# A hybrid RG-LRU and SSD decoder layer on one core: gate products of 64 rows, with ScalarE moving the halves

**Trace summary.** One profiled execution on the slowest core, in us unless ns is written; L12 is line 12 of the kernel. 1 busy time (PEld: TensorE's weight loads), 2 busy tenths in 40 slices (PEclk: granted clock), 3 DMA queues, 4 the chain that ended last, 5 costly groups with the idle time before them and its releaser, 6 DMA issues.

```text
span 2293.0 us, 31925 instructions
## 1 busy us (share of the span) xinstructions
PE 2250.4 (98%) x14313; PEld 2192.8 (96%) x14313; DVE 1019.1 (44%) x795; ACT 449.8 (20%) x560; POOL 754.0 (33%) x418
## 2 busy tenths in 40 slices
PE   7999999999999999999999999999999999999997
PEld 7999999999999999988888999999999999999997
DVE  5422122311233557867778586773231123212236
ACT  4100000000002225554453440120000001000102
POOL 4333333333333223343544542323333333333340
PEclk9999999999999999999999999999999999999999
DMA  4111111111112322310110422111111111111112
GB/s 141 52 50 47 47 47 47 47 47 47 47 42 79 129 75 92 113 52 31 49 42 27 172 82 86 47 46 47 47 47 47 47 46 47 47 47 47 47 55 74
DMA packets 48311, 138.86 MB, mean 61 GB/s; under 512 B 7592, under 2 KB 16296, under 8 KB 48176
## 3 DMA queue, kind: packets, MB, share of 16 engines
q1 hardware_dynamic: 47024, 135.78, 18.6%
q10 hardware_dynamic: 1152, 1.05, 0.1%
HBM read 118.19 MB, written 18.79 MB: 60 GB/s over the span
## 4 chain that ended last, share of the span: by engine, by line
PE 88%; DVE 7%; DVEq 2%; issue 1%; ACT 1%; DMA 1%; SPq 0%; ACTq 0%
PE set L556 82%; PE set L779 1%; DVEq L1288 1%; DVE lru_conv L1154 1%; PE pair L681 1%; PE set L681 1%; PE pair L689 1%; DVEq L1252 0%; DVE x L1410 0%; DVE xbc L1258 0%; DVE e L1253 0%; PE set L576 0%; DVE power L1291 0%; DVEq L1256 0%; PE set L714 0%
## 5 line engine op out<-in xcount | busy, mean ns | idle before, releaser
L452 POOL TENSOR_SCALAR w_hi<-w_raw 128x1024 fp32r<-128x1024 f32 (+1 forms) x182 | 193.6, 1064 | 1432.2 <-PE set L556 1236.4
L556 PE MATMUL set<-x_hi,w_hi 128*128 128x344 f32 x2112 | 450.2, 322 | 12.4 <-DVE x_lo L1057 12.4
L454 POOL TENSOR_TENSOR w_lo<-w_raw,w_hi 128x1024 fp32r<-128x1024 f32 (+1 forms) x182 | 445.8, 2450 | 26.8
L556 PE MATMUL set<-x_lo,w_hi 128*128 128x344 f32 x2112 | 448.9, 321 | 0.0
L556 PE MATMUL set<-x_hi,w_lo 128*128 128x344 f32 x2112 | 446.8, 320 | 0.0
L556 PEld LDWEIGHTS set<-x_hi,w_hi 128*128 128x128 f32 x2112 | 356.7, 188 | 13.1 <-issue 10.4
L556 PEld LDWEIGHTS set<-x_lo,w_hi 128*128 128x128 f32 x2112 | 358.3, 189 | 0.0
L556 PEld LDWEIGHTS set<-x_hi,w_lo 128*128 128x128 f32 x2112 | 352.8, 188 | 0.0
L1053 DVE TENSOR_TENSOR up<-set,rstd 128x1032 f32<-128x1032 f32 x43 | 53.0, 1233 | 419.7 <-PE set L556 419.7
L556 PE MATMUL set<-u_hi,w_hi 128*128 128x344 f32 x864 | 198.9, 338 | 12.4 <-DVE gelu L1053 5.5
L556 PE MATMUL set<-h_hi,w_hi 128*128 128x344 f32 x948 | 201.2, 321 | 0.8 <-DVE h_lo L1077 0.8
(11 more groups left out here) (242 smaller groups left out, 2582.9 us busy)
## 6 DMA issues: line engine op xcount, KB each, us to landing
w_raw<-in_gate_up SPq DMA_DIRECT2D x88, 512.0 KB, 3.6
w_raw<-in_w_in SPq DMA_DIRECT2D x36, 512.0 KB, 4.2
w_raw<-in_down SPq DMA_DIRECT2D x32, 512.0 KB, 3.5
w_raw<-in_w_out SPq DMA_DIRECT2D x16, 512.0 KB, 3.8
w_raw<-in_down SPq DMA_DIRECT2D x16, 384.0 KB, 3.1
x<-in_xt SPq DMA_DIRECT2D x8, 516.0 KB, 8.4
x_kept<-x SPq DMA_DIRECT2D x8, 516.0 KB, 4.9
mixed<-power SPq DMA_DIRECT2D x8, 516.0 KB, 2.9
```

The lines of the kernel that those rows point to most:

```text
L452: pool.tensor_scalar(w_hi[s][:, 0:n], w_raw[s][:, 0:n], 1.0, 0.0, ALU.mult, ALU.add)
L454: pool.tensor_tensor(w_lo[s][:, 0:n], w_raw[s][:, 0:n], w_hi[s][:, 0:n].bitcast(F32), ALU.subtract).then_inc(split, 1)
L556: end = pe.matmul(out[:, c, 0:CH], w[s][:, k * P:(k + 1) * P], x[:, kx, c * CH:(c + 1) * CH], start=(first and n == 0), stop=(last and n = ...
```

**Timings so far.**

| what | value |
|---|---|
| median of three runs | 2294.48 us (2293.94 to 2294.68) |
| profiled execution: its own time, its span | 2294.69 us, 2293.0 us |
| granted TensorE clock | 0.997 |
| PE busy | 2250.4 us (98%) |
| DVE busy | 1019.1 us (44%) |
| ACT busy | 449.8 us (20%) |
| POOL busy | 754.0 us (33%) |
| chain that ended last | PE 88%, DVE 7%, DVEq 2%, ACT 1% |

**Reference program.**

```python
xb = xf.reshape(B, L, LRU_HEADS, LRU_BS)          # 16 heads of 64
r  = sigmoid(einsum('blhi,hij->blhj', xb, gate_a_w) + gate_a_b)
ig = sigmoid(einsum('blhi,hij->blhj', xb, gate_x_w) + gate_x_b)
log_a = -LRU_C * r * softplus(-lam)
a = exp(log_a)
u = sqrt(-expm1(2.0 * log_a)) * (ig * xf)         # then h = a * h + u along the tokens
```

**Change tried.** Before, the weights of a gate were a 128x128 block-diagonal matrix of two heads, one for each gate, and each product used all 128 rows and filled all 128 output partitions with one gate. Now a product takes 64 rows, one head, with the weights of both gates side by side as its 128 columns: the first head's products go to `set1` (a on partitions 0 to 63, x on 64 to 127), the second head's to `pair` (x, then a). ScalarE applies the sigmoid to each half and writes it where the gate belongs, from the upper to the lower partitions or the other way where the two differ. There are as many large products as before and two small ones in place of two; the number of sigmoids goes from four to eight in each turn. The table of weights is half as large.

```diff
-                    for n in range(2):
-                        pe.matmul(set1[:, 2, n * DEC:(n + 1) * DEC], w[:, n, :], lacc[:, PROMPT:T],
-                                  start=True, stop=True)
-                    for n, out in enumerate((set1, pair)):
-                        for k in range(2):
-                            end = pe.matmul(out[:, k, :], w[:, n, :], lacc[:, k * 512:(k + 1) * 512], start=True, stop=True)
-                        end.then_inc(gate_products, 1)
+                    h0, h1 = slice(0, HD), slice(HD, P)
+                    pe.matmul(set1[:, 2, 0:DEC], w[h0, :], lacc[h0, PROMPT:T], start=True, stop=True).then_inc(gate_small, 1)
+                    for k in range(2):
+                        tokens = slice(k * 512, (k + 1) * 512)
+                        pe.matmul(pair[:, k, :], w[h1, :], lacc[h1, tokens], start=True, stop=True)
+                        end = pe.matmul(set1[:, k, :], w[h0, :], lacc[h0, tokens], start=True, stop=True)
+                    end.then_inc(gate_products, 1)
+                    pe.wait_ge(gate_small, c + 1)
+                    pe.matmul(set1[:, 2, DEC:2 * DEC], w[h1, :], lacc[h1, PROMPT:T],
+                              start=True, stop=True).then_inc(gate_products, 1)
...
-                for n, (to, bank, bias) in enumerate(((gate_a, set1, PAR_GA), (gate_x, pair, PAR_GX))):
-                    act.wait_ge(gate_products, 2 * t + n + 1)
-                    act.activation(halves(to[:, 0:PROMPT]), bank[:, 0:2, :], ACT.Sigmoid, bias=par[:, bias:bias + 1])
-                    act.activation(to[:, PROMPT:T], set1[:, 2, n * DEC:(n + 1) * DEC], ACT.Sigmoid,
-                                   bias=par[:, bias:bias + 1]).then_inc(gate_read, 1)
+                h0, h1 = slice(0, HD), slice(HD, P)
+
+                def sigmoid(to, source, at_rows, bias):
+                    return act.activation(to, source, ACT.Sigmoid, bias=par[at_rows, bias:bias + 1])
+
+                act.wait_ge(gate_products, 2 * t + 1)
+                for to, at_rows, bias in ((gate_a, h0, PAR_GA), (gate_x, h1, PAR_GX)):
+                    sigmoid(halves(to[h0, 0:PROMPT]), set1[at_rows, 0:2, :], at_rows, bias)
+                act.wait_ge(gate_products, 2 * t + 2)
+                for to, rows, at_rows, cols, bias in ((gate_a, h0, h0, 0, PAR_GA), (gate_x, h0, h1, 0, PAR_GX),
+                                                      (gate_a, h1, h1, DEC, PAR_GA), (gate_x, h1, h0, DEC, PAR_GX)):
+                    last = sigmoid(to[rows, PROMPT:T], set1[at_rows, 2, cols:cols + DEC], at_rows, bias)
+                last.then_inc(gate_read, 1)
+                for to, at_rows, bias in ((gate_a, h1, PAR_GA), (gate_x, h0, PAR_GX)):
+                    last = sigmoid(halves(to[h1, 0:PROMPT]), pair[at_rows, 0:2, :], at_rows, bias)
+                last.then_inc(gate_read, 1)
```

More of the change, by code:

```diff
@@ L235, in build @@
         cb = at("cb", Y + 8, [GROUPS, QC], skip=256)
-        gates = at("gates", Y + 8, [2, P], skip=512)
-        gates2 = at("gates2", Y + 8, [2, P], skip=768)
+        gates = at("gates", Y + 8, [P], skip=512)
+        gates2 = at("gates2", Y + 8, [P], skip=768)
         gate_a, gate_x, decay = (at(n, Y + 9 + k, [T]) for k, n in enumerate(("gate_a", "gate_x", "decay")))
@@ L298, in build @@
         skip_ready = sem("skip_ready")
+        gate_small = sem("gate_small")
         gates_landed, gate_products, gate_read = sem("gates_landed"), sem("gate_products"), sem("gate_read")
@@ L1467 @@
     pars[:, XT:, PAR_GA] = features(lru_gate_a_b[0])
-    pars[:, XT:, PAR_GX] = features(lru_gate_x_b[0])
+    pars[:, XT:, PAR_GX] = np.roll(features(lru_gate_x_b[0]), HD, axis=0)
     pars[:, XT:, PAR_LAM] = features(lru_lambda[0])
@@ L1472 @@
     hist_in = hist.transpose(0, 1, 3, 2).reshape(P, CT, HIST * DEC)
-    gates = np.zeros((KT, 2, P, P), np.float32)
-    for n, g in enumerate((lru_gate_a_w, lru_gate_x_w)):
-        g = np.asarray(g)[0].reshape(KT, 2, HD, HD)
-        gates[:, n, 0:HD, 0:HD] = g[:, 0]
-        gates[:, n, HD:P, HD:P] = g[:, 1]
-    gates = gates.transpose(0, 2, 1, 3)
+    gate_a, gate_x = (np.asarray(g)[0].reshape(KT, 2, HD, HD) for g in (lru_gate_a_w, lru_gate_x_w))
+    gates = np.concatenate([np.concatenate([gate_a[:, 0], gate_x[:, 0]], 2),
+                            np.concatenate([gate_x[:, 1], gate_a[:, 1]], 2)], 1)
     d_rows = np.broadcast_to(np.asarray(ssd_d)[0][:, None], (HEADS, HD)).reshape(DM)
```

**Forecast.** It took the loop as bound by TensorE up to the output products, then VectorE's chain to its `ly` read. Seven 1.5 us waits (10.5 us), less 0 to 1.8 us saved, gave about +10 us: 2304.5 us, range 2300.5 to 2308.5.

**After the run.** The edit cost 0.70% of the run time.

| | before | after |
|---|---|---|
| median | 2294.58 us (4 runs, 2293.94 to 2295.10) | 2310.14 us (4 runs, 2309.59 to 2311.99) |
| span of the profiled execution | 2293.0 us | 2308.6 us |
| granted TensorE clock | 0.997 | 0.993 |
| ACT busy | 449.8 us (20%), 560 instructions | 474.2 us (21%), 592 instructions |
| PE busy | 2250.4 us (98%) | 2248.0 us (97%) |

The ratio is 1.0070, 95% interval 1.0057 to 1.0084: slower by 15.6 us. The direction was forecast; the size was not, as 2310.14 us lies above the range of 2300.5 to 2308.5 us.

A forecast was written before the change was run, and what follows sets the result against it.

The forecast's parts named there:

- The gate products lie in the shadow of VectorE's chain, so halving their array time wins nothing but in the first turn.: Gate products in the LRU/SSD loop: about 1.8 us less array time only lengthens the `lx` wait; first turn saves 0 to 1.8.
- ScalarE's time goes by columns, not rows.: ScalarE's sigmoids: cost set by columns, from 8x512 PSUM reads at 0.57 us against 1.12 us for 128x1024.
- Four more sigmoids a turn end 2.3 us later.: ScalarE, each turn: two more large at 1.00 us and two small at 0.15 us; end moves from 1022.67 to near 1024.97.
- the 10 us predicted: Whole kernel: 10.5 us of waits at `turn`, less 0 to 1.8 us saved in the first turn and any small waits.
- the mechanism and the slack: TensorE's `turn` needs all sigmoids read and has 0.8 us of slack, so ScalarE's later end makes it wait.
- The transposes wait 1.5 us.: TensorE's `turn`, in seven turns: waits 1.5 us for the last sigmoid, and this loss is not won back.
- 10.5 were predicted: Loop total of TensorE's waits at `turn`: 7 x 1.5 = 10.5 us.
- VectorE absorbs its later start.: VectorE in the loop: its later start costs nothing, as it idles 2.70 us before `lru_in`.

**Why the prediction was right about the direction and wrong about the size.**

The main cause of the 15.6 us is ScalarE: the eight half-row sigmoids of a turn end 3.15 us later than the four whole-row ones did, and TensorE's next transposes (`turn`), which write over the gates' bank and had 0.8 us of slack, start about 2.4 us later in each of the seven turns behind the first. A turn of the loop went from 40.2 to 42.67 us. With the sigmoids alone cut into halves, and the gate products as before, the kernel already lost 23.8 us; with the 64-row products alone it lost 2.8 us.

Step by step:

- *The gate products lie in the shadow of VectorE's chain, so halving their array time wins nothing but in the first turn.* Right. Eight large passes took 1.82 us (973.56 to 975.38) where they had taken about 3.6; the first turn gained 1.35 us, the later ones waited 2.48 instead of 0.73 us for VectorE ahead of the next input products (`lx`). The Trainium skill's page "TensorEngine Tiling (Array Packing)", section PSUM Bottleneck, says that tiling speeds up TensorE but not the emptying of PSUM, the memory that the products land in. The trace agrees: the products' time halved, and a read of PSUM still took 1.11 us. But it is the doubled number of reads that made them the limit: with the 64-row products and four reads as before, no wait for them was left.
- *ScalarE's time goes by columns, not rows.* Right: 64x1024 took 1.11 us, 128x1024 had taken 1.12.
- *Four more sigmoids a turn end 2.3 us later.* This is the step that failed, in its size. It took the spacing of whole-row sigmoids, 1.00 us after a large one and 0.15 after a small one, for half-row ones. Those do not overlap: 1.12 and 0.28 us, over eight of them and the last one's end 3.15 us in all. The 0.85 us more in each of seven turns are 6 us, about the gap between the 10 us predicted and the 15.6 measured. With eight whole-row sigmoids in place of four the kernel took 2304.33 us, 9.1 us more than before, and about 10 were predicted for the change; so the mechanism and the slack were right, and the mis-sized term is the spacing: half rows lose the overlap that it counted on. The Trainium skill's page "ScalarE: Activation LUTs", section What ACT_TABLE_LOAD costs, states that back-to-back ACTIVATEs overlap by about 93 ns. The trace agrees for 128 rows (0.11 to 0.12 us) and not for alternating halves of 64 rows, where the overlap is nil; there the measurement decides.
- *The transposes wait 1.5 us.* Too small by that same term: `turn` starts 2.38 us later in turn 2. Seven turns cost 2.46 us more each on average (17.2 us), where 10.5 were predicted.
- *VectorE absorbs its later start.* Right: it still idles 2.52 us before its read of `lx`, and had 2.70.

What the prediction did not think of is TensorE's clock, and that it cost nothing within the loop is luck of place. In the changed kernel the clock fell to 1.2 GHz after the wait of about 2.5 us before `lx`, in five of the last six turns; but there TensorE had to wait for ScalarE in any case, and a turn with the fall (42.67 us) and the one without (42.69 us) took the same time. One more fall, behind a wait outside the loop that was as long before, cost 1.3 us in the profiled execution; that the change caused it is not shown. With the gate products issued twice, so that TensorE did not idle before `lx`, the fall moved behind the wait at the transposes, and the kernel took 2318.64 us, 23.3 us more than the kernel before on the same chip, where the change alone took 15.6 more. With the sigmoids alone cut into halves the fall stood in that same place (a granted clock of 0.58 over 2 us), and that explains why they cost more (23.8 us) than the whole change (15.6 us).

ScalarE's extra time holds TensorE up over the whole turn, and not only at the transposes. With the products issued twice and the transposes' wait cut down to the reads of the one bank that they write, the kernel took 2303.44 us: 15.2 us less than with the full wait, and still 8.1 us more than the kernel before, with a new wait of 1.1 us per turn for the ScalarE exponential that the output products read.

Left open: why half-row sigmoids do not overlap. Halves in place show it as well as halves that move, so the move is not the reason; whether it is the number of rows or the change from one half to the other was not tried. Fewer rows in the second of two instructions are not enough: in the kernel before, a copy of 8 rows started at 836.47 us, 0.09 us before the 128-row instruction ahead of it had ended (836.24 + 0.32 us). Why the clock falls after some waits of 2.2 to 2.5 us and not after others is open too.

**What to carry to other kernels.**

Before making products cheaper, see what TensorE waits for right behind them: here it was another engine, and the saving became idle time. When a change splits an engine's instructions, count them at the spacing of the new form and not of the old, and hold the sum against the slack of the next thing that waits for it. An idle time of TensorE has two prices, its own length and a possible fall of the clock behind it, and the second is only paid where no other wait covers it.

**What the runs showed of the hardware that was not expected.**

Two half-row ScalarE instructions in a row, over alternating halves, do not overlap (1.12 us start to start at 1.11 us each), where whole-row ones of as many columns do (1.00 us at 1.12). After waits of 2.2 to 2.5 us TensorE's granted clock fell to 0.50 in many turns but not in all: in three of six with the products alone, five of six in the changed kernel, and all six with the sigmoids alone. A wait of 2.56 us in the kernel before had the clock at 1.00 behind it. After waits of 0.73 us (kernel before) and of 1.39 us (eight whole-row sigmoids) turn 2 ran at 1.00. Where nothing hides it, such a fall costs 1.57 us.
